# Forgetting attention moved in between the tiles of its own projection

### What is the reference?

```python
h = rms_norm_2(x, norm_w)                       # 512 x 1024
proj = h @ w_in                                 # 1024 x (4 * 1024 + 8)
q, k, v, z, f_logit = split(proj)               # 1024 columns each, 8 for f_logit
log_f = log_sigmoid(f_logit + b_f)
c = cumsum(log_f, axis=tokens)                  # per head
s = q @ k.T / sqrt(128) + c[query] - c[key]     # -inf where key > query
o = softmax(s) @ v
x = x + (o * silu(z)) @ w_out
```

### Which lines change?

The order of the tiles becomes: tile 0 the forget gates, then for each head h its q, k and v (tiles 1 + 3h to 3 + 3h), then the eight tiles of z (25 to 32). All 33 are written out. The chain of the forget gates moves to steps 0 to 2. `plan` puts the attention between the tiles: with k = 4 + 3h, behind the second k-block of tile k the transposes of v of head h ("t"), behind its last k-block the decay product ("d"), behind the last k-block of tile k + 1 units 4h and 4h + 1 ("c"), behind that of k + 2 unit 4h + 2, of k + 3 unit 4h + 3. Since tile k + 3 is the next head's tile k, its list is: step of unit 4h + 3, then "t" and "d" of head h + 1. Projection tiles from 4 on use banks 0 and 1 (the last one bank 3), scores 2 and 3, transposes 4 and 5, values 6, and bank 7 serves the turned v and the decay product in turn. q and k, v, the mask and the decay have two slots each. Gate and split for the output product are done in steps 30 to 32 into buffers of their own (`oh`, `ol`), and `fox_out` stays in the same block, with no barrier.

```diff
+        def fox_block(k):
+            if k > 3 * H8:
+                return k - 1
+            return H8 * ((k - 1) % 3) + (k - 1) // 3
...
+                if k == 0:
+                    return [(0, H8, v, 4 * D)]
+                return [(0, P, v, fox_block(k) * P)]
...
-            if full < 4 or name in ("swa_in", "mix_in", "gdn_in", "ple") or name.endswith("_down"):
+            if full < 4 or name in ("swa_in", "mix_in", "gdn_in", "fox_in", "ple") or name.endswith("_down"):
...
+            groups = [(TB * hd + TB - 1, F[:, hd, :], lambda b: b[:, :]) for hd in range(H8)]
+            at_pe, at_dve, at_act = softmax_steps("fox", units, groups, room, c, ((2, 3), (4, 5), (6,)))
+            plan = {}
+            for hd in range(H8):
+                k = 4 + 3 * hd
+                for at, what in ((k, [("t", hd), ("d", hd)]), (k + 1, [("c", 4 * hd), ("c", 4 * hd + 1)]),
+                                 (k + 2, [("c", 4 * hd + 2)]), (k + 3, [("c", 4 * hd + 3)])):
+                    plan[at] = plan.get(at, []) + what
+            for x in range(4):
+                plan[29 + x] = [("c", U + x)]
...
+            def pe_do(pe, kind, x):
+                if kind == "t":
+                    pe.wait_ge(evac, ev0 + 3 * x + 4)
+                    if x:
+                        pe.wait_ge(decay_in, x)
+                    for t in range(TB):
+                        m = pe.transpose(ps[VT][:, t * P:t * P + P], vf[:, x % 2, t * P:t * P + P], ident[:, :])
+                    m.then_inc(turned, 1)
+                elif kind == "d":
+                    if x == 0:
+                        pe.wait_ge(fsel, 4)
+                        pe.wait_ge(fd, 9)
+                    pe.wait_ge(taken, turned0 + x + 1)
+                    pe.matmul(ps[VT][:, :], nsel[:, x, :], fhl[:, :], start=True, stop=True).then_inc(decay_mm, 1)
+                else:
...
+                    at_pe(pe, x)
+
+            def dve_do(dve, kind, x):
+                if kind == "t":
+                    if x >= 2:
+                        dve.wait_ge(pv_done, u_fox + TB * (x - 1))
+                    dve.wait_ge(turned, turned0 + x + 1)
+                    nc.vector.tensor_copy(vt[:, :, head_v(x)], ps[VT].rearrange("p (t q) -> p t q", t=TB)).then_inc(taken, 1)
+                elif kind == "c":
+                    at_dve(dve, x)
...
+            def pe_amid(pe, k, b):
+                todo = plan.get(k, [])
+                for q, (kind, x) in enumerate(todo):
+                    if (1 if kind == "t" else DB - 1) == b:
+                        pe_do(pe, kind, x)
...
+            def dve_amid(dve, k):
+                if k == 2:
                     dve.wait_ge(fsel, 4)
                     dve.wait_ge(fd, 4)
...
+                for kind, x in plan.get(k, []):
+                    dve_do(dve, kind, x)
+                for b in {30: (0, 1), 31: (2, 3), 32: (4, 5)}.get(k, ()):
+                    gate(dve, b)
+                for b in {31: (0, 1), 32: (2, 3)}.get(k, ()):
+                    low(dve, b)
+
+            def act_amid(act, k):
+                if k == 1:
+                    act.preload_act_table_set("natural_log_exp_and_others")
                     act.wait_ge(fd, 1)
...
-            joint.close()
-            with ExitStack() as c2:
...
-                with nc.Block() as block:
...
-            sums, block, pro = resid_out("fox_out", *gate_x(lambda b: qkv[:, 24 + b, :]),
...
+            sums, block, pro = resid_out("fox_out", x_act, x_dve, gain=vA[:, col["norm_w_2"] + 2 * DB:col["norm_w_2"] + 3 * DB],
+                                         block=block, x_hi=oh, x_lo=ol)
```

More of the change, by code:

```diff
@@ L2220, in pe_beside @@
[L2220 to L2226, removed]
-            def dve_beside(dve, k):
[L2229 to L2236, removed]
+                for u in range(U):
+                    hd, qb = u // TB, u % TB
+                    w = (qb + 1) * P
+                    pool.wait_ge(decay_in, hd + 1)
+                    if u >= 2:
+                        pool.wait_ge(z_done, u_fox + u - 1)
+                    nc.gpsimd.affine_select(out=slot[:, u % 2, 0:w], in_=decay[:, hd % 2, 0:w], compare_op=ALU.is_ge,
+                                            fill=-NEG, base=qb * P, pattern=[[-1, w]], channel_multiplier=1).then_inc(bias_in, 1)
@@ new lines, in bank @@
+            def bank(k):
+                return HEAD if k == 4 * DB else two_banks(k)
+            def f_evac(dve, i, j, ev0_):
+                k = 4 * i + j
+                src = ps[bank(k)]
+                hd, part = (k - 1) // 3, (k - 1) % 3
+                if k == 0:
+                    nc.vector.tensor_tensor(fl[:, 0, :], src[0:H8, :], rstd[0:H8, :], ALU.mult).then_inc(evac, 1)
+                elif k > 3 * H8:
+                    nc.vector.tensor_tensor(zs[:, k - 3 * H8 - 1, :], src[:, :], rstd[:, :], ALU.mult).then_inc(evac, 1)
+                elif part == 0:
+                    if hd >= 2:
+                        dve.wait_ge(scored, u_fox + TB * (hd - 1))
+                    nc.vector.scalar_tensor_tensor(out=qk[:, hd % 2, 0, :], in0=src[:, :], scalar=-(P ** -0.5), in1=rstd[:, :],
+                                                   op0=ALU.mult, op1=ALU.mult).then_inc(evac, 1)
+                elif part == 1:
+                    nc.vector.tensor_tensor(qk[:, hd % 2, 1, :], src[:, :], rstd[:, :], ALU.mult).then_inc(evac, 1)
+                else:
+                    if hd >= 2:
+                        dve.wait_ge(turned, turned0 + hd - 1)
+                    nc.vector.tensor_tensor(vf[:, hd % 2, :], src[:, :], rstd[:, :], ALU.mult).then_inc(evac, 1)
@@ L2339, in kernel_program @@
-            joint = ExitStack()
-            sums, block, pro = resid_out("fox_out", *gate_x(lambda b: qkv[:, 24 + b, :]),
-                                         gain=vA[:, col["norm_w_2"] + 2 * DB:col["norm_w_2"] + 3 * DB], joint=joint)
+                for kind, x in plan.get(k, []):
+                    act_do(act, kind, x)
+                for b in {29: (0, 1, 2, 3), 30: (4,), 31: (5,), 32: (6,)}.get(k, ()):
+                    silu(act, b)
+                for b in {30: (0, 1), 31: (2, 3), 32: (4, 5)}.get(k, ()):
+                    high(act, b)
@@ new lines, in kernel_program, with x_act @@
+            in_proj("fox_in", vA[:, col["norm_w_2"] + DB:col["norm_w_2"] + 2 * DB], None, sums=sums, block=block, pro=pro,
+                    tails=dict(sp=sp_tail, pool=pool_tail),
+                    beside=dict(pe_amid=pe_amid, dve=dve_beside, dve_amid=dve_amid, act_amid=act_amid,
+                                bank_of=lambda i, j: bank(4 * i + j)),
+                    evac_dve=f_evac)
+            def x_act(act):
+                silu(act, 7)
+                for b in (6, 7):
+                    high(act, b)
@@ L2345, in kernel_program, with x_dve @@
+            def x_dve(dve):
+                gate(dve, 6)
+                low(dve, 4)
+                low(dve, 5)
+                gate(dve, 7)
+                low(dve, 6)
+                low(dve, 7)
+            sums, block, pro = resid_out("fox_out", x_act, x_dve, gain=vA[:, col["norm_w_2"] + 2 * DB:col["norm_w_2"] + 3 * DB],
+                                         block=block, x_hi=oh, x_lo=ol)
         with ExitStack() as c:
```

93 lines of the change are left out of this document (54 added, 39 removed).

### What did one profiled run look like?

The page is one execution under the profiler, slowest core; times in us unless marked ns, Lnnn a source line. Parts: engine busy times, 40 slices in busy tenths (PEclk is TensorE's granted clock), DMA queues, the critical chain, the costliest instruction groups (busy, mean ns, idle before and its releaser), DMA issues. The chain is left out here.

```text
span 2245.4 us, 29101 instructions
## 1 busy us (share of the span) xinstructions
PE 2167.7 (97%) x10810; PEld 1750.9 (78%) x10810; DVE 1141.6 (51%) x1823; ACT 866.2 (39%) x1422; POOL 413.1 (18%) x454
## 2 busy tenths in 40 slices
PE   7999999999999999999899999999999998999999
PEld 6888887766677888888788878886788887886667
DVE  5444323644466444323575544335566686665444
ACT  4322223564334222223432233225446753543453
POOL 2111101212324111000220010001110242024441
PEclk9999999999999999999999999999999997999999
DMA  4333333611112333333233346750143211243111
GB/s 143 112 94 95 101 94 83 112 47 57 57 47 76 110 95 93 106 94 88 66 106 95 94 72 104 93 97 11 48 127 90 67 50 36 67 109 66 48 47 47
DMA packets 359450, 182.13 MB, mean 81 GB/s; under 512 B 42053, under 2 KB 356142, under 8 KB 358958
## 3 DMA queue, kind: packets, MB, share of 16 engines
q1 hardware_dynamic: 359000, 180.57, 32.2%
q10 hardware_dynamic: 342, 0.12, 0.0%
HBM read 176.14 MB, written 4.52 MB: 80 GB/s over the span
## 5 line engine op out<-in xcount | busy, mean ns | idle before, releaser
L329 PE MATMUL ps<-xh,wh 128*128 128x512 f32 x1904 | 757.7, 398 | 1.5 <-DVE wl L296 1.5
L331 PE MATMUL ps<-xh,wl 128*128 128x512 f32 x1904 | 742.4, 390 | 0.0
L330 PE MATMUL ps<-xl,wh 128*128 128x512 f32 x1904 | 741.5, 389 | 0.0
L296 DVE TENSOR_TENSOR wl<-raw,wh 128x1024 fp32r<-128x1024 f32 x328 | 416.4, 1270 | 400.7 <-ACT wh L286 395.6
L286 ACT ACTIVATE wh<-raw 128x1024 fp32r<-128x1024 f32 x328 | 341.3, 1043 | 359.9 <-PE ps L331 313.2
L329 PEld LDWEIGHTS ps<-xh,wh 128*128 128x128 f32 x1904 | 357.5, 188 | 83.7 <-issue 10.6
L331 PEld LDWEIGHTS ps<-xh,wl 128*128 128x128 f32 x1904 | 357.4, 188 | 76.3
L330 PEld LDWEIGHTS ps<-xl,wh 128*128 128x128 f32 x1904 | 357.8, 188 | 72.4 <-issue 2.4
L471 POOL TENSOR_TENSOR acc<-acc,sq 128x512 f32<-128x512 f32 x72 | 101.6, 1412 | 258.8 <-ACT sq L913 166.2
L478 PE MATMUL ps<-xh,wh 128*128 128x512 f32 x288 | 121.1, 421 | 20.9 <-ACT xh L410 8.1
L329 PE MATMUL ps<-a_hi,wh 128*128 128x512 f32 x352 | 137.0, 389 | 0.0
(11 more groups left out here) (414 smaller groups left out, 2547.7 us busy)
## 6 DMA issues: line engine op xcount, KB each, us to landing
raw<-in_w_ffn_gate SPq DMA_DIRECT2D x44, 512.0 KB, 3.8
raw<-in_w_ffn_up SPq DMA_DIRECT2D x44, 512.0 KB, 3.8
raw<-in_w_ffn_down SPq DMA_DIRECT2D x32, 512.0 KB, 3.9
raw<-in_conv_w_in SPq DMA_DIRECT2D x32, 512.0 KB, 4.0
raw<-in_fox_w_in SPq DMA_DIRECT2D x32, 512.0 KB, 11.5
raw<-in_gdn_w_in SPq DMA_DIRECT2D x32, 512.0 KB, 4.1
raw<-in_w_in SPq DMA_DIRECT2D x24, 512.0 KB, 3.8
raw<-in_swa_w_in SPq DMA_DIRECT2D x32, 256.0 KB, 3.8
```

Of the source, the lines that this page charges most:

```text
L296: nc.vector.tensor_tensor(wl[s][:, 0:kb, :], raw[r][:, 0:kb, :], wh[s][:, 0:kb, :].bitcast(F32), ALU.subtract).then_inc(lo_done, 1)
L329: pe.matmul(o, wh[s][:, kb, :], x_hi, start=start, stop=False)
L330: pe.matmul(o, wh[s][:, kb, :], x_lo, start=False, stop=False)
L331: return pe.matmul(o, wl[s][:, kb, :], x_hi, start=False, stop=stop)
```

### How long did it take before?

| | |
|---|---|
| median of 3 runs | 2246.73 us (2245.84 to 2247.43) |
| profiled execution | 2247.12 us, its span 2245.4 us |
| PE, PEld, DVE, ACT, POOL busy | 97%, 78%, 51%, 39%, 18% of the span |
| granted TensorE clock, mean | 0.981 |

### What happened to the run time?

The edit hardly moved the run time (+0.47%).

The changed kernel takes 2258.09 us (median of 5 runs, 2257.98 to 2259.55) against 2246.73 before: 1.0047 times as long, with a 95% interval from 1.0036 to 1.0058. Its profiled execution took 2259.55 us with a span of 2257.8, 12.4 more than the span of 2245.4 before.

What follows compares the result with a forecast made beforehand. TensorE, busy nearly throughout, was taken to bound the stretch of 294.91 us. 2247.1 - 11.9 + 10.5 + 7.8 + 8.5 = 2262.0, and 0.4 less against the median: 2261.5 us (2257 to 2266).

Steps and rivals of the forecast that it cites:

- The sum without waits: TensorE's work from fox projection to output product if nothing waits: 283.0 against 294.91 us, a gain of 11.9.
- The row with the decay product: Behind tiles 7 to 25, TensorE waits 1.5 us for VectorE's value copy in seven heads: 10.5 us.
- Rival B: At the seven decay products VectorE is no later than TensorE, saving 10.5 us; with loads on time 2242.5 us; chance 0.15.
- The start: In tile 4, transposes of v wait 5.6 us behind the forget gates' chain, plus 2.2 of half clock: 7.8 us.
- The first loads: At the head, k's slow load behind q's costs 6.3 us of waiting and 2.2 of half clock: 8.5 us.
- rival A: At the head, the first loads are on time because blocks 0 and 8 overlap or differ: 2253.0 us, chance 0.26.
- Rival C: In later tiles (head 4, block 24), a late load stops the units for 5 to 10 us: 2267 to 2272, chance 0.12.
- The output product: At its start no idle time, its operand being prepared beside tiles 30 to 32; uncovered it would be 2.55 us.

Runs made afterwards that it cites:

- all_three: The changed kernel with the edits of copy_first, late_gates and other_head together: 2231.18 us, 0.993 of the kernel before.
- copy_first: The changed kernel with VectorE's copy of the turned v ahead of the unit's step instead of behind it: 2245.43 us, 0.9992 of before.
- late_gates: The changed kernel with the forget gates' chain on ScalarE and VectorE two steps later and head 0's decay product in tile 5: 2252.87 us.
- late_sums: As late_gates, but ScalarE's table load and three steps stay in step 1: 2252.85 us, 1.0025 of before.
- other_head: The changed kernel with heads in the order 1, 2, 3, 0, 4 to 7, so column blocks 1, 9, 17 load first: 2252.71 us.
- loads_alone: The changed kernel with twelve loads of 128 fox weight columns at its end, each alone: 2393.52 us in a single execution.

### Why the prediction came out as it did

The direction, the mechanisms and their places were right; the time was 3.4 us under the forecast: 1.7 in this stage, 0.8 in stages that the change leaves alone, and the rest because the profiled execution lies 1.5 above the median and not 0.4. That the sum came so close has some luck in it: the order alone was 3.7 us better than forecast, and half clock that was not in the forecast took 3.2 of that back. Term by term, in us (the first row is read from all_three, whose order differs only in the heads' order and the place of head 0's decay product):

| step | forecast | measured | from |
|---|---|---|---|
| order without waits | -11.9 | -15.6 | all_three: 280.36 - 1.00 idle, against 294.91 |
| seven decay products | +10.5 | +10.9 | 7 x (1.48 + 0.07) |
| half clock behind them | none | +3.2 | two tiles that took 1.6 more |
| start, wait | +5.6 | +5.6 | 5.41, and 0.22 ahead of tile 7's transposes |
| start, half clock | +2.2 | +2.8 | half of 5.58 |
| first loads, wait | +6.3 | +3.8 | 4.25 - 0.48 |
| first loads, half clock | +2.2 | +2.5 | half of 5.07 |
| sum | +14.9 | +13.2 | |

**The sum without waits** was the term with the largest error, 3.7 us, on the safe side. With distances of starts in all_three added up by line, the units take 42.8 instead of 43.8 us, most of it in the values product, 0.214 us a block of 128 keys and not 0.223. The turning of v takes 0.35 us a head (1460.84 to 1461.19 in the changed kernel, below) and not 0.59, so 2.9 instead of 4.7. The tiles, the head and the changes of operands together take 230.3 instead of 231.1; 5.58 us per tile between insertions, where 5.64 was taken.

```profile
1460.84 0.60 PE L2288 MATMUL ps<-ident,fox_vf 128*128 128x128 f32 x4
1461.19 0.48 PE L333 MATMUL ps<-xh,wh 128*128 128x512 f32 x1
```

**The row with the decay product** was right to a tenth: 2.88 us from score to copy's end and 1.48 of wait, against 2.88 and 1.5. Durations of single steps from the attention before held inside the new order. copy_first shows that the order of VectorE's queue is the cause. Rival B falls with it; its price, 10.5 us, is what the edit took away in idle time (10.4), and 3.2 of half clock went with it. This half clock was missed: I reckoned one only behind idle times of several microseconds.

**The start** was right: 5.41 against 5.6, and late_gates and late_sums share it out between VectorE's chain (3.6) and ScalarE's (1.8). ScalarE's table load in the changed kernel:

```profile
1378.13 1.28 ACT L2372 ACT_TABLE_LOAD   x1
1379.43 0.63 ACT L2374 ACTIVATE fox_f<-fox_f 8x512 f32<-8x512 f32 x1
```

The chain's first step starts 1.30 us after the load began, as Exp does in the earlier trace rows, and the load begins 0.02 us after the split ahead of it ends (1377.05 + 1.06 = 1378.11). The drain that the Trainium skill (page "ScalarE: Activation LUTs", section "What ACT_TABLE_LOAD costs") adds is not there in this place either, so leaving it out was right.

**The first loads** were right in kind and a third too large in size. The split of k waited for the transfer, shown by ScalarE:

```profile
1346.35 1.06 ACT L290 ACTIVATE wh<-raw 128x1024 fp32r<-128x1024 f32 x1 [2.28 <-DMA raw<-in_fox_w_in]
...
1353.69 1.06 ACT L290 ACTIVATE wh<-raw 128x1024 fp32r<-128x1024 f32 x1 [3.68 <-DMA raw<-in_fox_w_in]
```

The mis-sized step is the 9 to 11 us between the landings of q and k, taken from block 8 before: the splits are 7.3 us apart. (By its own terms the forecast's lower bound is 1354.4 - 1349.21 = 5.2 us, not 5.4.) Alone, block 8 takes 13.6 us, so two slow loads share part of their time, somewhere between rival A's full overlap and none. That blocks 0, 8 and 16 are slow by themselves was shown by other_head and loads_alone; rival A falls, and with it the sum that the prediction worked out from the Trainium skill (page "DMA: Bandwidth & Descriptors", section "How a descriptor splits into AXI transactions"). By that rule every block splits alike, so what sets them apart here is something else.

**Rival C** did not come: no matmul waited for a later load, not even in other_head, where blocks 0, 8 and 16 come in a row in the middle of the stage. **The output product** started without waiting, as forecast.

### What carries over to other kernels?

Work that is put between an engine's matmuls brings its steps into the other engines' queues, and there its place in the row decides, not its length: here seven copies of 0.68 us cost 10.4 us of idle time behind a step that waits for a score and none in front of it. When a stage loses the idle time between its parts, look for the steps that had used it: a chain of small steps, or a slow transfer that had always been followed by a quick one. Count a version's gain without waits and its waits apart: here the gain of 15.6 us was there all along, under 28.8 us of new waits and half clock.

### What did the hardware show that was not expected?

Equal idle times had unequal consequences for TensorE's clock. In the changed kernel the seven waits of 1.48 us are alike, yet only behind the fourth and the seventh did the granted clock fall. Behind the fourth it was 0.50 (1.2 GHz) for 3.39 us, and the fall came 1.46 us after the matmuls had gone on (1492.92). In the same place behind the second, whose matmuls go on at 1443.78, it was 1.00 (2.4 GHz):

```profile
1494.38:1497.77 3.39, 3.39 (x9) 2.65 (x8) 1.23 (x1) 0.67 (x1) 0.53 (x2) 0.50 0.09 16
1445.24:1448.63 3.39, 3.39 (x16) 2.82 (x15) 1.23 (x1) 0.68 (x1) 0.54 (x2) 1.00 0.06 9
```

In late_gates it was the second and the fifth, in late_sums the third and the sixth, in other_head again the fourth and the seventh: two falls three waits apart each time, 1.6 us each. The 1.84 us in late_sums, a single idle time, had none behind them:

```profile
1386.10:1391.00 4.90, 4.90 (x24) 4.12 (x25) 4.76 (x7) 0.06 (x1) 0.00 (x0) 1.00 1.05 175
```

The 4.25 and 5.41 us had half clock from the first matmul on. What sets this apart is not shown; that such a wait may cost more than its length is.

How long a load of 128 columns of this weight (4104 columns) takes depends on its first column: with nothing beside the transfer 13.6 to 14.3 us at a multiple of 1024, 11.4 and 11.5 when it begins 64 further, 8.1 to 8.9 from the five other starts tried, and 5.3 to 5.4 from issue to landing for blocks 5, 13 and 21 inside the changed kernel.
